# First block: convolution behind its projection, a kept normalized input, and the delta heads' norm by columns

## The chip, the cores and the metric

The kernel runs on one core of one Trainium2 chip. The metric is device time in microseconds of one execution of the whole program. The program is one launch; everything between the loading of the constants and the last store counts.

## The reference, cut to what matters

The program is two blocks of a network on 512 tokens of width 1024. The first block normalizes its input, projects it for two branches (gated delta rule and dilated attention), joins the branches and adds a sparse layer of experts. The second block does not change. What the change touches is the input's normalization and the delta branch:

```python
xn = rmsnorm(h, norm_mix[layer])
(dq, dk, dv, dz, da, db, aq, ak, av, gate_dn, gate_da) = split_columns(xn @ w_in[layer], IN_WIDTHS)
...
qkv = jax.nn.silu(centred_depthwise_conv(jnp.concatenate([q, k, v], axis=-1), conv_w))
q, k, v = split_columns(qkv, (DN_KEY_W, DN_KEY_W, DN_VAL_W))
q, k, v = l2norm(heads(q, DN_DK)), l2norm(heads(k, DN_DK)), heads(v, DN_DV)
...
o = rmsnorm(o, out_norm) * jax.nn.silu(z.reshape(bsz, s, DN_HEADS, DN_DV).astype(f32))
```

The convolution has four taps along the tokens, one weight per channel and tap. There are 12 channel tiles of 128 (four heads each of q, k, v), and the output norm runs over the 128 channels of each head.

## The kernel before, in words

Activations lie transposed: 128 channels on the partitions, the 512 tokens along the free axis, one tile per 128 channels. Matrix products in full precision are made of three passes with operands split into a high part (rounded to `fp32r`) and a low part (the rest). Each piece of work is a `stage`: a block in which every engine has its own list of instructions with semaphore waits, and which ends with a barrier of all engines (shown as L115). The semaphores of the stages come from a store of 132 (`Numbers.take`); when a stage wants more than are left, a barrier with a clearing is put ahead of it (L93). Before the change the store runs out ahead of the delta heads' norm: the stages up to the scan have taken 126, and `rmsnorm` wants 9.

The first block runs in this order. `dilated_attention` normalizes the input (`norm_split`, "norm_mix"), which gives a pair of high and low tiles `xn`, and keeps the reciprocal root in `k.mix_root`; it projects q, k and v of the attention and attends. `gated_delta` loads its parameters, then normalizes the input again (L1129, "norm_dn", `again=True`: the root is reused, the scaling and the splitting are not), projects q, k, v (`gemm` "dn_qkv", 12 tiles) and z ("dn_z", 4 tiles), and the gates (`raw_gates`). The next stage computes the decay gates in short instructions, and behind them on VectorE the convolution: three groups of four tiles, per tile one `tensor_scalar` (L1197) and three `scalar_tensor_tensor` (L1200), with ScalarE's SiLU (L1225) behind. Then come the norm of queries and keys by columns (L1230 to L1285: squares, one column sum per 128 tokens on TensorE, root and reciprocal on a few columns, spreading back by TensorE, scaling), the solve and the scan. At the end the delta heads are normalized with the general `rmsnorm` (L1298: squares, four sums of 512 tokens over a full matrix of ones, root and reciprocal on 4 x 512 columns, scaling), and a stage of its own multiplies by the gate z (L1303). `merge_branches` normalizes the input a third time (L1653).

In `gemm` SyncE fetches weight tiles into four slots as the low parts free them. ScalarE makes the high part of a unit's weights (L264) and evicts the tile before (`act`, L1132 for "dn_qkv"); VectorE makes the low part (L285), and a callback `dve` may do more with the evicted tile; TensorE runs the 24 products of a unit (L307 to L309) once its low part is there. High and low parts have two buffers, so a unit's split starts when the unit two before it is done. The first four tiles are unrolled, the other eight run in a hardware loop of four tiles per turn, where the tile's number is a register. The orders of ScalarE and VectorE for unit j are the split of j and then the eviction of j - 1.

Of the kernel before, what the change touches and what calls it, by code (L numbers as in the profile page):

```python
# [17 lines left out]
F32 = mybir.dt.float32  # L18
F32R = mybir.dt.float32r
# [4 lines left out]
P = 128  # L24
BANK = 512
D = 1024
T = 512
# [168 lines left out]
def gemm(k, name, ring, w, banks, plan, act=None, dve=None, then=None, pool=None):  # L196
# [16 lines left out]
    with stage(k, f"{name}_high", f"{name}_low", f"{name}_used", f"{name}_acted",  # L213
# [42 lines left out]
        def _(eng):  # L256
            def evict(tile, slot):
                eng.wait_ge(used, tile * pieces + pieces)
                act(tile, slot, slot * banks).then_inc(acted if dve else evicted, 1)

# [8 lines left out]
            if act:  # L269
                evict(tiles - 1, B - 1)  # L270

# [707 lines left out]
def dilated_attention(k, io, x, scale, out):  # L979
# [7 lines left out]
    with buffers(k) as sb:  # L987
# [5 lines left out]
        with buffers(k) as sb_x:  # L993
            xn = split_pair(sb_x, "xn", KD, T)
            norm_split(k, "norm_mix", x, T, scale, parts=xn, root=k.mix_root)
            with weight_ring(k) as ring:
                gemm(k, "da_q", ring, w_q, 1, [[(0, T, terms_of(xn, KD), True, True)]],
                     act=lambda t, s, b: nc.scalar.activation(q[:, t, :], ps[:, b, :], ACT.Copy,
                                                              scale=float(P) ** -0.5), then=w_k)
                gemm(k, "da_k", ring, w_k, 1, [[(0, T, terms_of(xn, KD), True, True)]],  # L1000
                     act=lambda t, s, b: nc.scalar.activation(kk[:, t, :], ps[:, b, :], ACT.Copy))


            with buffers(k) as sb2, stage(k, "dv_w0", "dv_w1", "dv_bias", "dv_high", "dv_low",
                                          "dv_products", "dv_evicted") \
                    as (block, w0, w1, biased, high, low, products, evicted):
                PARTS, HK = 4, KD // 4
                raw = sb2("raw", [P, 2, HK * BANK])
                hi = sb2("hi", [P, 2, HK * BANK], F32R)
                lo = sb2("lo", [P, 2, HK * BANK], F32R)  # L1010
                arrived = (w0, w1)

                @block.sync
                def _(sp):
                    for u in range(PARTS * G):
                        wait_from(sp, low, u - 1)
                        g, part_no = divmod(u, PARTS)
                        sp.dma_start(raw[:, u % 2, :],
                                     io["w_dav"][g, :, part_no * HK * BANK:(part_no + 1) * HK * BANK])\
                            .then_inc(arrived[u % 2], 16)  # L1020
                    sp.dma_start(bias[:, :], io["da_bias"]).then_inc(biased, 16)
                    sp.wait_ge(biased, 16)

                @block.tensor
                def _(pe):
                    for u in range(PARTS * G):
                        g, part_no = divmod(u, PARTS)
                        pe.wait_ge(low, u + 1)
                        for t in range(TB):
                            j = g * TB + t  # L1030
                            bank = j % 8
                            if part_no == 0:
                                wait_from(pe, evicted, j - 7)
                            tok = slice(t * P, (t + 1) * P)
                            for c in range(HK):
                                x_hi, x_lo = (piece[:, part_no * HK + c, tok] for piece in xn)
# [47 lines left out]
        attention(k, "da", units, P, G, 11 * P + P)  # L1084


def gated_delta(k, io, x, scale, out):

# [2390 lines left out]
```

## Time and profile before

| | us |
|---|---|
| median of three runs | 4513.05 (4511.41 to 4513.7) |
| the profiled execution, its own time | 4509.47 |
| span in its trace | 4507.7 |
| TensorE busy (share of the span) | 4128.6 (92%) |
| VectorE busy | 2209.9 (49%) |
| ScalarE busy | 1462.9 (32%) |
| GpSimd busy | 691.9 (15%) |

The difference between span and time is 1.8 us around the first and last instruction. Shares are averages over stages with different limits: in a projection TensorE is the limit, in a normalization it idles. The line of the chain of waits covers only the last stage, because barriers cut it; the useful views here are the busy time by stretches of the span and the timeline.

In the rows below PE is TensorE, PEld its weight loads, DVE VectorE, ACT ScalarE, POOL GpSimd, SP SyncE. A timeline row is start, length, engine, line, operation, output<-inputs, shape, count, and in brackets the idle time before and who ended it. PEclk is the granted clock of TensorE as a share of 2.4 GHz; its two levels are 1.00 and 0.50 (1.2 GHz).

### The profile page before, as it was taken

What the parts mean: (1) busy time and instruction counts of PE and PEld (TensorE: products, weight loads), DVE (VectorE), ACT (ScalarE), POOL (GpSimd) and SP (SyncE); (2) the same over time, 40 slices, a digit from 0 to 9 for tenths busy, and PEclk for the clock granted to TensorE, in tenths of its full rate; (3) what the DMA queues carried; (4) which work ended last, traced back from release to release, by engine and by line L of the source; (5) the groups of instructions that cost most, each with busy time, mean ns of one, the idle gap of its engine ahead of it and who ended that gap; (6) DMA issues with size and microseconds to landing.
All of it is one profiled execution on the core that took longest, in us unless ns stands there. A gap on an engine that the chain in (4) does not pass through costs nothing. (4 is left out here: it accounts for less than half of the span.)

```text
span 4507.7 us, 58825 instructions
## 1 busy us (share of the span) xinstructions
PE 4128.6 (92%) x23656; PEld 3514.4 (78%) x23656; DVE 2209.9 (49%) x4122; ACT 1462.9 (32%) x2359; POOL 691.9 (15%) x640
## 2 busy tenths in 40 slices
PE   6997578697999999999999989998999989999998
PEld 5776477475788888888888878777888878778998
DVE  2242443533678655477776545354333344454444
ACT  2232344222233333322222234273212124263222
POOL 0000043110077877000011000100000000000000
PEclk8998789898999999999999989899999999999999
DMA  2212000442366678887887611102211111103232
GB/s 96 80 50 85 0 1 1 145 154 75 119 141 147 133 155 193 249 274 263 267 266 262 239 56 58 51 2 71 66 61 65 61 49 62 68 2 100 93 98 75
DMA packets 257172, 499.62 MB, mean 111 GB/s; under 512 B 121936, under 2 KB 123856, under 8 KB 256144
## 3 DMA queue, kind: packets, MB, share of 16 engines
q1 hardware_dynamic: 205200, 445.51, 31.3%
q0 software_dynamic: 51712, 50.49, 5.2%
q8 instruction: 182, 2.98, 0.3%
q14 instruction: 78, 0.64, 0.0%
HBM read 426.57 MB, written 69.34 MB: 110 GB/s over the span
## 5 line engine op out<-in xcount | busy, mean ns | idle before, releaser
L456 PE MATMUL psum<-h_hi,w_hi 128*128 128x258 f32 (+2 forms) x2176 | 700.9, 322 | 46.5 <-DVE w_lo L422 26.3
L456 PE MATMUL psum<-h_lo,w_hi 128*128 128x258 f32 (+2 forms) x2176 | 695.3, 320 | 0.0
L456 PE MATMUL psum<-h_hi,w_lo 128*128 128x258 f32 (+2 forms) x2176 | 694.9, 319 | 0.0
L2122 DVE TENSOR_TENSOR ex_w_lo<-ex_raw,ex_w_hi 128x1024 fp32r<-128x1024 f32 x256 | 313.4, 1224 | 414.0 <-ACT ex_w_hi L1976 405.3
L1853 POOL DMA_INDIRECT gates<-gate,cell x256 | 443.4, 1732 | 320.7 <-DVE gate L2079 196.3
L456 PEld LDWEIGHTS psum<-h_hi,w_hi 128*128 128x128 f32 x2176 | 416.0, 191 | 85.7 <-issue 26.8
L456 PEld LDWEIGHTS psum<-h_lo,w_hi 128*128 128x128 f32 x2176 | 415.9, 191 | 32.5 <-issue 1.4
L456 PEld LDWEIGHTS psum<-h_hi,w_lo 128*128 128x128 f32 x2176 | 416.0, 191 | 29.4
L1976 ACT ACTIVATE ex_w_hi<-ex_raw 128x1024 fp32r<-128x1024 f32 x256 | 270.2, 1056 | 481.9 <-PE psum L1933 481.9
L1905 PE MATMUL psum<-xn_ffn_hi,ex_w_hi 128*128 128x512 f32 x1024 | 404.0, 395 | 4.2 <-DVE ex_w_lo L2122 4.2
L1906 PE MATMUL psum<-xn_ffn_lo,ex_w_hi 128*128 128x512 f32 x1024 | 399.6, 390 | 0.0
L1907 PE MATMUL psum<-xn_ffn_hi,ex_w_lo 128*128 128x512 f32 x1024 | 399.4, 390 | 0.0
L1931 PE MATMUL psum<-weighted,ex_w_hi 128*128 128x512 f32 x1024 | 398.3, 389 | 0.0
L1932 PE MATMUL psum<-weighted,ex_w_hi 128*128 128x512 f32 x1024 | 398.3, 389 | 0.0
L1933 PE MATMUL psum<-weighted,ex_w_lo 128*128 128x512 f32 x1024 | 398.3, 389 | 0.0
L422 DVE TENSOR_TENSOR w_lo<-w_raw,w_hi 128x1024 fp32r<-128x1024 f32 (+1 forms) x200 | 240.6, 1204 | 286.7 <-ACT w_hi L404 286.3
L404 ACT ACTIVATE w_hi<-w_raw 128x1024 fp32r<-128x1024 f32 (+1 forms) x200 | 206.6, 1033 | 343.9 <-PE psum L456 305.2
L456 PE MATMUL psum<-mixed_in_hi,w_hi 128*128 128x512 f32 (+1 forms) x720 | 257.6, 358 | 21.3 <-DVE mixed_in_lo L2993 17.5
L307 PE MATMUL psum<-xn_hi,w_hi 128*128 128x512 f32 x448 | 179.2, 400 | 104.2 <-DVE w_lo L285 104.2
L285 DVE TENSOR_TENSOR w_lo<-w_raw,w_hi 128x1024 fp32r<-128x1024 f32 (+1 forms) x96 | 108.8, 1136 | 332.5 <-ACT w_hi L264 332.3
L456 PE MATMUL psum<-mixed_in_lo,w_hi 128*128 128x512 f32 (+1 forms) x720 | 256.6, 356 | 0.0
L456 PE MATMUL psum<-mixed_in_hi,w_lo 128*128 128x512 f32 (+1 forms) x720 | 256.1, 356 | 0.0
(455 smaller groups left out, 7302.1 us busy)
## 6 DMA issues: line engine op xcount, KB each, us to landing
ex_raw<-in_peer_u SPq DMA_DIRECT2D x128, 512.0 KB
ex_raw<-in_peer_v SPq DMA_DIRECT2D x128, 512.0 KB
peer_qk<-in_w_mod SPq DMA_DIRECT2D x96, 512.0 KB, 5.0
gelus<-gelu SPq DMA_DIRECT2D x128, 256.0 KB
small<-gates POOLq DMA_DIRECT2D x128, 256.0 KB, 5.0
peer_qk<-gelus SPq DMA_DIRECT2D x128, 256.0 KB, 4.1
w_raw<-in_w_in SPq DMA_DIRECT2D x48, 512.0 KB, 3.3
w_raw<-in_w_gate SPq DMA_DIRECT2D x44, 512.0 KB, 3.2
```

Of the source, the lines that this page charges most:

```text
L404: nc.scalar.activation(ring.hi[:, n % 2, 0:width], raw_of(n), ACT.Copy)\
L422: nc.vector.tensor_tensor(ring.lo[:, n % 2, 0:width], raw_of(n), ring.hi[:, n % 2, 0:width].bitcast(F32), ALU.subtract).then_inc(s["low"], 1)
L456: last = nc.tensor.matmul(o, a, b, start=(begins and i == 0 and j == 0), stop=(ends and i == len(todo) - 1 and j == len(pairs) - 1))
L1853: nc.gpsimd.indirect_dma_start(cells, bass.IndirectOffsetOnAxis(ap=cell[:, t, j:j + 1], axis=0), gate[:, t, j:j + 1], None, compute_op=ALU ...
L1905: nc.tensor.matmul(o, a, xn[0][:, t, :], start=(t == 0), stop=False)
L1906: nc.tensor.matmul(o, a, xn[1][:, t, :], start=False, stop=False)
L1907: last = nc.tensor.matmul(o, b, xn[0][:, t, :], start=False, stop=(t == KD - 1))
L1931: nc.tensor.matmul(ps[:, bank, :], a, hi, start=(e == 0), stop=False)
L1932: nc.tensor.matmul(ps[:, bank, :], a, lo, start=False, stop=False)
L1933: last = nc.tensor.matmul(ps[:, bank, :], b, hi, start=False, stop=(e == P - 1))
L1976: nc.scalar.activation(w_hi[:, n % PARTS, :], raw[:, n % RAW, :], ACT.Copy)\
L2122: V.tensor_tensor(w_lo[:, n % PARTS, :], raw[:, n % RAW, :], w_hi[:, n % PARTS, :].bitcast(F32), ALU.subtract)\
```

## The change

Three things change, all in the first block.

- The pair `xn` is allocated once, at the right edge of SBUF, normalized in `dilated_attention` and handed on to `gated_delta`; the normalization "norm_dn" is gone, and the room is given back behind `raw_gates`.
- The convolution moves into the projection "dn_qkv" as its `dve` callback, one tile at a time, with a wait between its four instructions; SiLU follows on ScalarE, one tile later, as the new callback `late`. The gate stage loses both.
- `rmsnorm` "dn_norm" and the gating stage become one stage "dg", built like the norm of queries and keys: column sums per 128 tokens, root and reciprocal on 16 columns, spreading by TensorE. The product with z is taken on VectorE while the sums run, and the norm's weight and the spread root are applied together.

The diff, without the lines that are only indented anew:

```diff
-def gemm(k, name, ring, w, banks, plan, act=None, dve=None, then=None, pool=None):
+def gemm(k, name, ring, w, banks, plan, act=None, dve=None, then=None, pool=None, late=None):
...
             def evict(tile, slot):
                 eng.wait_ge(used, tile * pieces + pieces)
                 act(tile, slot, slot * banks).then_inc(acted if dve else evicted, 1)
+                if late and not (type(tile) is int and tile == 0):
+                    eng.wait_ge(evicted, tile)
+                    late(tile - 1)
...
             if act:
                 evict(tiles - 1, B - 1)
+            if late:
+                eng.wait_ge(evicted, tiles)
+                late(tiles - 1)
...
-            with buffers(k) as sb3:
-                xn = split_pair(sb3, "xn", KD, T)
-                norm_split(k, "norm_dn", x, T, scale, parts=xn, root=k.mix_root, again=True)
-                with weight_ring(k) as ring:
-                    gemm(k, "dn_qkv", ring, w_qkv, 1, [[(0, T, terms_of(xn, KD), True, True)]],
-                         act=lambda t, s, b: nc.scalar.activation(raw[:, t, LEFT:LEFT + T],
-                                                                  ps[:, b, :], ACT.Copy), then=w_z)
...
+            with weight_ring(k) as ring:
+                def convolve(t, s, b, eng, own):
+                    V = nc.vector
+                    last = V.tensor_scalar(mixed[:, t, :], raw[:, t, 0:T], cw[:, t, 0:1], None,
+                                           ALU.mult)
+                    for j in range(1, DN_CONV):
+                        last.then_inc(own, 1)
+                        eng.wait_ge(own, t * (DN_CONV - 1) + j)
+                        last = V.scalar_tensor_tensor(mixed[:, t, :], raw[:, t, j:j + T],
+                                                      cw[:, t, j:j + 1], mixed[:, t, :],
+                                                      ALU.mult, ALU.add)
+                    return last
+                gemm(k, "dn_qkv", ring, w_qkv, 1, [[(0, T, terms_of(xn, KD), True, True)]],
+                     act=lambda t, s, b: nc.scalar.activation(raw[:, t, LEFT:LEFT + T],
+                                                              ps[:, b, :], ACT.Copy), then=w_z,
+                     dve=convolve,
+                     late=lambda t: nc.scalar.activation(mixed[:, t, :], mixed[:, t, :], ACT.Silu))
...
+            raw_gates(k, xn, w_ab, ab_sb)
+            xn_room.close()
...
-                    for c0 in range(0, C, 4):
-                        for j in range(DN_CONV):
-                            for c in range(c0, c0 + 4):
...
-                    for c in range(C):
-                        act.wait_ge(convolved, c + 1)
-                        chain.mark(nc.scalar.activation(mixed[:, c, :], mixed[:, c, :], ACT.Silu))
...
-        rmsnorm(k, "dn_norm", out, H, T, normed_out[:, 0:H, :], k.ones, P, lambda t, part: one_col,
-                groups=[[h] for h in range(H)])
...
+            col = sb2("dg_cols", [P, H * TB])
+            sq, og = mixed[:, 0:H, :], mixed[:, H:2 * H, :]
+            @block.scalar
+            def _(act):
+                for h in range(H):
+                    nc.scalar.activation(sq[:, h, :], out[:, h, :], ACT.Square).then_inc(squared, 1)
+                act.wait_ge(meaned, 1)
+                nc.scalar.activation(col[:, :], col[:, :], ACT.Sqrt).then_inc(rooted, 1)
+            @block.tensor
+            def _(pe):
+                for h in range(H):
+                    pe.wait_ge(squared, h + 1)
+                    for t in range(TB):
+                        last = nc.tensor.matmul(ps[:, 0, h * TB + t:h * TB + t + 1],
+                                                sq[:, h, t * P:(t + 1) * P], k.ones[:, 0:1],
+                                                start=True, stop=True)
+                last.then_inc(summed, 1)
+                pe.wait_ge(inverted, 1)
...
+                        last = nc.tensor.matmul(ps[:, 1 + h, t * P:(t + 1) * P],
+                                                col[:, i:i + 1].broadcast_to([P, P]), k.ident,
+                                                start=True, stop=True)
+                    last.then_inc(spread, 1)
+            @block.vector
+            def _(dve):
+                for h in range(H):
+                    nc.vector.tensor_tensor(og[:, h, :], out[:, h, :], z[:, h, :], ALU.mult)\
+                        .then_inc(gated, 1)
...
+                nc.vector.reciprocal(col[:, :], col[:, :]).then_inc(inverted, 1)
...
+                    nc.vector.scalar_tensor_tensor(out[:, h, :], og[:, h, :], out_norm,
+                                                   ps[:, 1 + h, :], ALU.mult, ALU.mult)\
+                        .then_inc(done, 1)
...
+        with buffers(k) as sb2, ExitStack() as xn_room:
+            xn = split_pair(xn_room.enter_context(buffers(k, "right")), "xn", KD, T)
...
+            dilated_attention(k, io, xt, norm_mix, o_da, xn)
...
+                gated_delta(k, io, o_dn, xn, xn_room)
```

The new stage "dg" takes 8 semaphores in place of 10, and "norm_dn" with its 9 and one of the gate stage are gone.

## Rows read from the trace of the kernel before

**Rows 1.** Page, section 2: busy tenths of TensorE in 40 equal slices of the span.

```profile
PE   6997578697999999999999989998999989999998
```

**Rows 2.** Busy time of each engine in four stretches: length, engines, granted clock (PEclk), DMA.

```profile
484.50:490.00 5.50, 0.67 (x6) 0.32 (x4) 0.76 (x4) 4.17 (x8) 0.00 (x0) 0.82 0.00 1
...
492.00:524.00 32.00, 0.00 (x0) 0.00 (x0) 30.23 (x53) 9.88 (x17) 0.00 (x0) 0.50 0.00 0
...
531.00:538.60 7.60, 7.60 (x36) 7.56 (x36) 0.00 (x0) 0.00 (x0) 0.00 (x0) 0.50 0.00 0
...
787.00:800.00 13.00, 0.01 (x1) 0.00 (x0) 12.95 (x5) 1.40 (x3) 0.00 (x0) 0.68 0.00 0
```

**Rows 3.** Timeline (start, length in us) around the second normalization, VectorE and SyncE's queue.

```profile
363.67 2.08 DVE L605 SCALAR_TENSOR_TENSOR normed<-x,norms,mix_root 128x512 f32<-128x512 f32 x3 [7.79 <-PEq L115]
...
376.27 16.56 SPq L226 DMA_DIRECT2D w_raw<-in_w_dn  x7
```

**Rows 4.** Timeline of the gate stage's end and the stage behind it.

```profile
493.11 0.19 DVE L1190 TENSOR_TENSOR dn_beta_eg<-gate_tmp,dn_beta 128x32 f32<-128x32 f32 x1 [0.53 <-ACT dn_decay_all L1221]
...
521.20 2.62 ACT L1225 ACTIVATE dn_qkv<-dn_qkv 128x512 f32<-128x512 f32 x4 [7.29 <-DVE dn_qkv L1200]
...
524.15 4.26 ACT L1239 ACTIVATE l_sq<-dn_qkv 128x512 f32<-128x512 f32 x8 [0.34 <-PEq L115]
```

**Rows 5.** The convolution's two source lines: durations in ns, minimum/median/maximum.

```profile
L1197 DVE TENSOR_SCALAR dn_qkv<-dn_raw,dn_conv x12: 479/482/490, 493.3 to 514.3; 128x512 f32<-128x512 f32 x12
...
L1200 DVE SCALAR_TENSOR_TENSOR dn_qkv<-dn_raw,dn_conv,dn_qkv x36: 743/747/752, 495.0 to 522.4; 128x512 f32<-128x512 f32 x36
```

**Rows 6.** Timeline inside the delta projection, ScalarE and VectorE, two looped tiles and the last.

```profile
438.58 0.60 ACT L1132 ACTIVATE dn_raw<-psum 128x512 f32 x1 [3.89 <-PE psum L309]
...
439.07 1.05 ACT L264 ACTIVATE w_hi<-w_raw 128x1024 fp32r<-128x1024 f32 x1
...
440.15 1.23 DVE L285 TENSOR_TENSOR w_lo<-w_raw,w_hi 128x1024 fp32r<-128x1024 f32 x1 [4.21 <-ACT w_hi L264]
...
444.02 0.60 ACT L1132 ACTIVATE dn_raw<-psum 128x512 f32 x1 [3.89 <-PE psum L309]
...
449.36 0.60 ACT L1132 ACTIVATE dn_raw<-psum 128x512 f32<-128x512 f32 x1 [4.74 <-PE psum L309]
...
450.29 2.00 ACT L264 ACTIVATE w_hi<-w_raw 128x1024 fp32r<-128x1024 f32 x2 [0.33 <-PEq L115]
```

**Rows 7.** Timeline of VectorE inside one looped tile of the merge projection.

```profile
920.50 0.68 DVE L1667 TENSOR_TENSOR part<-sig,psum 128x512 f32<-128x512 f32 x1
...
921.22 0.69 DVE L1670 TENSOR_TENSOR part<-part 128x512 f32<-128x512 f32 x1
...
922.05 0.43 DVE L1673 CAST merged_hi<-part 128x512 f32 x1
```

**Rows 8.** Groups of ScalarE by line: the table load of the merge projection.

```profile
L1661 ACT ACT_TABLE_LOAD x1 | 1.3, 1283 | 0.0
```

**Rows 9.** Timeline from the scan's end to the merge's normalization.

```profile
780.49 0.69 DVE L1626 TENSOR_TENSOR o_dn<-o_dn,psum 128x512 f32<-128x512 f32 x1 [2.15 <-PE psum L1588]
...
782.63 2.19 ACT L528 ACTIVATE dn_qkv<-o_dn 128x512 f32<-128x512 f32 x4 [35.94 <-PEq L93]
...
803.80 2.29 DVE L1303 TENSOR_TENSOR o_dn<-dn_qkv,dn_z 128x2048 f32<-128x2048 f32 x1 [0.39 <-PEq L115]
...
806.68 2.08 DVE L605 SCALAR_TENSOR_TENSOR normed<-x,norms,mix_root 128x512 f32<-128x512 f32 x3 [0.60 <-PEq L115]
```

**Rows 10.** Timeline of the norm of the delta queries and keys.

```profile
524.83 13.81 PE L1254 MATMUL psum<-square,l_sq 128*128 128x1 f32 x64 [32.88 <-ACT l_sq L1239]
...
544.88 0.69 DVE L1282 SCALAR_TENSOR_TENSOR dn_qkv<-dn_qkv,psum 128x512 f32<-128x512 f32 x1 [0.21 <-PE psum L1261]
...
549.20 3.71 PE L1269 MATMUL psum<-square,dn_qkv 128*128 128x128 f32 x32 [0.78 <-DVE dn_qkv L1282]
```

More of the change, by code:

```diff
@@ L1063, in _ @@
-                @block.vector
-                def _(dve):
-                    for u in range(PARTS * G):
-                        dve.wait_ge(high, u + 1)
-                        nc.vector.tensor_tensor(lo[:, u % 2, :], raw[:, u % 2, :],
-                                                hi[:, u % 2, :].bitcast(F32), ALU.subtract)\
-                            .then_inc(low, 1)
+                            act.wait_ge(products, (g * PARTS + PARTS - 1) * TB + t + 1)
+                            nc.scalar.activation(v[:, t, g * BANK:(g + 1) * BANK],
+                                                 ps[:, j % 8, :], ACT.Copy).then_inc(evicted, 1)
@@ L1071, in dilated_attention @@
+            @block.vector
+            def _(dve):
+                for u in range(PARTS * G):
+                    dve.wait_ge(high, u + 1)
+                    nc.vector.tensor_tensor(lo[:, u % 2, :], raw[:, u % 2, :],
+                                            hi[:, u % 2, :].bitcast(F32), ALU.subtract)\
+                        .then_inc(low, 1)
         units = []
@@ L1084, in dilated_attention, with gated_delta @@
         attention(k, "da", units, P, G, 11 * P + P)
-def gated_delta(k, io, x, scale, out):
+def gated_delta(k, io, out, xn, xn_room):
     nc, ps = k.nc, k.ps
@@ L1301, in _ @@
             @block.vector
             def _(dve):
-                nc.vector.tensor_tensor(out[:, :, :], normed_out[:, 0:H, :], z[:, :, :], ALU.mult)\
-                    .then_inc(gated, 1)
-                dve.wait_ge(gated, 1)
+                for h in range(H):
+                    nc.vector.tensor_tensor(og[:, h, :], out[:, h, :], z[:, h, :], ALU.mult)\
+                        .then_inc(gated, 1)
+                dve.wait_ge(summed, 1)
+                nc.vector.tensor_scalar(col[:, :], ps[:, 0, 0:H * TB], 1.0 / P, EPS, ALU.mult,
+                                        ALU.add).then_inc(meaned, 1)
@@ new lines, in _ @@
+                dve.wait_ge(rooted, 1)
+                nc.vector.reciprocal(col[:, :], col[:, :]).then_inc(inverted, 1)
+                dve.wait_ge(gated, H)
+                for h in range(H):
+                    dve.wait_ge(spread, h + 1)
+                    nc.vector.scalar_tensor_tensor(out[:, h, :], og[:, h, :], out_norm,
+                                                   ps[:, 1 + h, :], ALU.mult, ALU.mult)\
+                        .then_inc(done, 1)
+                dve.wait_ge(done, H)
```

151 lines of the change are left out of this document (66 added, 85 removed).

## The prediction

> **What bounds the kernel now.** TensorE carries the kernel: in 40 slices of 112.7 us its busy digit is 9 almost everywhere [rows 1]. The weak digits are the first nine slices, up to about 1,000 us, where the first block runs. I therefore read that part by stretches and looked for those in which TensorE has nothing to do and another engine works alone; there the time of that engine is the time of the kernel. The stretch from 492 to 524 us is the largest: TensorE 0.00 us busy, VectorE 30.23 [rows 2]. From 787 to 800 us it is the same with VectorE 12.95. The third is the second normalization of the input, found in the timeline between the parameter loads and the first weight fetch of the delta projections [rows 3]. Inside a projection it is the other way round: TensorE works without a gap, and ScalarE and VectorE wait for it [rows 6]. So what is taken out of the three stretches comes off the end, and what is put under a projection is free as long as it fits there. Every stage ends in a barrier of all engines, so terms of different stages add.
>
> **Step 1: the second normalization goes.** Its first VectorE instruction stands at 363.67 us, directly behind the parameter loads; the first fetch of delta weights, held back by the stage's end, at 376.27 [rows 3]. The fetch moves to the former's place: -12.6 us. The weights' own latency, the split and TensorE's start at the low clock follow as before. Keeping the pair costs space alone: no instruction, no DMA. The recomputation in `merge_branches` stays.
>
> **Step 2: the convolution leaves the gate stage.** The last gate product ends at 493.11+0.19 = 493.30 us. Behind it come 12 multiplies and 36 multiply-adds, the last SiLU, and the squares of the next stage at 524.15 [rows 4]. Without them the squares start one stage change after 493.30. A change after a VectorE end takes 806.68-806.09 = 0.59 us [rows 9], one after a ScalarE end 450.29-449.96 = 0.33 [rows 6]. With 0.59: 524.15-493.89 = -30.3 us (ends 30.3 and 30.5). The column sums that follow ran at the low clock before (0.50, 531 to 538.6) and will again: TensorE has by then done nothing but tiny products since 484.5, and that stretch already ends at the low level [rows 2].
>
> **Step 3: the convolution inside the projection.** A tile's four instructions take 0.482 + 3x0.747 = 2.72 us [rows 5] with three links in which one waits for the other. In the merge projection's loop a linked instruction with fixed addresses began 921.22-(920.50+0.68) = 0.04 us after its predecessor's end, one with a register address 922.05-(921.22+0.69) = 0.14 [rows 7]. That a link can hide the address is open; I take 0.04 (it is how the last, unlooped tile runs) and keep 0.14 as the other end: 2.84 to 3.14 us. Does it fit? Count from the start of a tile's eviction; the next one is 444.02-438.58 = 5.44 us later [rows 6], and TensorE's next unit begins about 0.2 us before that, at 5.24. The eviction ends at 0.60, the convolution at 3.48; behind it on VectorE waits the low half of the next weights, 1.23 us, which now ends at 4.7 (before: 440.15+1.23-438.58 = 2.80). So 0.5 us of cover is left, 0.2 with the longer links. On ScalarE the SiLU of the tile before (2.62 us for four [rows 4]) comes between the eviction and the next high half: that half ends near 2.2 instead of 439.07+1.05-438.58 = 1.54, ahead of the convolution. What SiLU waits for, the previous tile's convolution, ended about 2 us earlier. A table load for SiLU belongs to the first tiles: in the merge loop a sigmoid stood among copies with a single load for all eight tiles [rows 8]; at the 1.28 us of that row the high half would still be ready before VectorE is. The weight fetches of SP wait for the low halves and move 1.9 us later, with four slots of 5.44 us in hand. Price in steady state: nothing, VectorE's slack being the cover. If the cover is gone, the wait falls on every second tile only (a late tile moves the clock of the next one back): with 0.28 us, twice the longer link, before each of the four instructions the low half is 0.5 us late, and 4 of the 8 looped tiles pay, +1.9 us. I take 0.
>
> The last tile has no cover. Its eviction ended at 449.96, and the next stage's split began at 450.29 [rows 6]. Now 0.04 + 2.84 of convolution, 0.04 and 0.65 of SiLU come between: **+3.6 us** (3.5 to 4.0).
>
> **Step 4: the delta heads' norm.** Before: scan's last addition ends at 780.49+0.69 = 781.18; the next normalization starts at 806.68 [rows 9]. After, from 781.18: a stage change, 0.59 (the semaphore clearing that made it 1.45 here, 782.63-781.18, moves behind the new stage, where the semaphores run out instead: 116+8 fit into 132, 9 more don't); first square to first column sum 524.83-524.15 = 0.68 [rows 4, 10]; so the sums begin at 782.45. They are 16 sums of two passes each. A pass takes 3.71/32 = 0.116 us at the high clock, 13.81/64 = 0.216 at the low one [rows 10]. The gating products (4 x 0.69) lie beside them on VectorE, the square root's table load beside them on ScalarE. Which clock holds is the question. TensorE worked until 780.5. After earlier work of other kinds the clock stayed at 2.4 GHz for another 4.7 us (0.68 over the 13 us from 787) or 3.5 us (0.82 over the 5.5 us from 484.5), then went to 1.2 [rows 2]. In the middle, at 784.6, some 19 passes are done; 13 more at 0.216 end at 787.6 with the pipeline's tail. From the sums' end (524.83+13.81 = 538.64) to the end of the fourth scaled head the norm of the delta keys, built the same way, took 544.88+0.69-538.64 = 6.93 [rows 10]: end at 794.5. With the change of stage and the clearing, 1.45, the next normalization starts at 796.0: **-10.7 us**. Ends: the clock holds throughout, 13 x 0.1 = 1.3 us less on the sums and about 1.5 on the spreading (15 passes of its first two heads), -13.5; it is low from the first sum, 19 x 0.1 = 1.9 us more, -8.8.
>
> Here a rule speaks against my middle. In this trace uninterrupted column sums left the clock where it was: 7.60 us busy out of 7.60 at 0.50 [rows 2]. The Trainium skill (TensorE: Matmul & The Clock Gate, Part 1: The HAM clock gate) says that the throttled state is the default and that activity releases it; taken by its words the sums count as activity and hold the clock, and step 4 would be -13.5 us. I follow the row.
>
> **Sum.** -12.6 -30.3 +3.6 -10.7 = -50.0 us. Against the profiled execution's own 4509.47 us that is 4459.5; the median of the three runs, 4513.05, stands 3.6 us above it. The prediction is made on the median: 4463.0.
>
> **Rivals.**
> (a) VectorE becomes the bound of the projection. For it: cover of 0.2 to 0.5 us in 5.44, and addresses from registers on three operands, which no row here shows together. Against it: the merge loop's links. With 0.28 per instruction 4464.9; with twice that the low half is 1.6 us late on 4 tiles, 4469.4.
> (b) The clock holds through the new norm stage, as in the far end of step 4: 4460.2. The rule above is the reason to keep it.
> (c) The clock is down from the stage's first sum; the two intervals of rows 2 differ by 1.2 us, and a third may be shorter than either: 4464.9.
> (d) Slower. One mechanism, in the delta projection: the convolution with register addresses takes far longer than the same instructions with fixed ones, and TensorE's wait before a unit grows to the 3.5 us after which the clock fell in rows 2. That is the case from 0.64 + x + 1.23 = 5.24 + 3.5, x = 6.9 us per tile. Then units run at half the clock, 10.9 us instead of 5.44: 11 x 5.4 = +60 us, and the uncovered tail is 4.1 longer: 4463 + 64 = 4527. Against it: x is 2.84 by rows 5, and a register address cost 0.1 us in rows 7.
> That the change doesn't do what it says: only the normalization could be meant to vanish twice, and the second copy is plainly left in place; it is not in the sum.
>
> **Chances.** Forecast 0.62, (a) 0.15, (b) 0.08, (c) 0.10, (d) 0.02, something unseen 0.03. What a measurement of this kernel can tell from no change is about 0.2%, 9 us. All but (d) and a part of the unseen lie 43 us or more below: faster 0.96, same 0.02, slower 0.02. The range runs from (b) on the profiled execution's own level (4509.47-52.8 = 4456.7) to the far end of (a) with a microsecond of spread: 4456 to 4470.
>
> **What would show it.** Right: SP's first fetch of the delta weights near 363.7; 48 convolution instructions between the low halves, unit spacing still 5.44 us, TensorE idle before a unit only at the stage's start; the split of the next stage 3.6 us further behind the last eviction; no VectorE stretch of 30 us, with the key squares about 0.6 us after the last gate product; in the new norm stage reciprocals of 16 columns in place of 13 us, the clock falling inside the sums, and 14.8 us from the scan's end to the merge's normalization in place of 25.5. Wrong: low halves that end after 5.24 and TensorE waiting for them (step 3), a stage change dearer than 0.6 (steps 1 and 2), sums at one clock throughout (step 4).

## The result, and the profile after

The changed kernel takes 4471.12 us (median of four runs, 4466.18 to 4474.31) against 4512.57 for the kernel before in the same session (4511.41 to 4513.7): ratio 0.9906, 95% interval 0.9893 to 0.9918. It is faster by 41.4 us where 50.0 were forecast, and stands 1.1 us above the range. Its profiled execution took 4471.2 us with a span of 4469.4.

In the profiled pair all of the difference lies ahead of the merge: its normalization starts at 767.84 us in place of 806.68 [rows 9], 38.84 earlier, and the span is 38.3 shorter. So the account can be made up to that point, by stretches between marks that both traces have. The last column is the change that was forecast; the column "both phases" is an experiment told below.

| stretch, up to | before | changed | both phases | forecast change |
|---|---|---|---|---|
| the parameter loads | 356.89 | 361.91 | 356.95 | 0 |
| first fetch of delta weights | 19.38 | 6.64 | 6.79 | -12.6 |
| first eviction of dn_raw | 13.2 | 13.5 | 14.4 | 0 |
| last eviction of dn_raw | 59.9 | 62.9 | 61.8 | 0 |
| first eviction of dn_z | 10.7 | 14.9 | 14.4 | +3.6 |
| last eviction of dn_z | 16.3 | 16.8 | 16.3 | 0 |
| end of the last gate product | 17.0 | 18.5 | 18.5 | 0 |
| key squares | 30.85 | 0.55 | 0.57 | -30.3 |
| end of the scan | 257.0 | 257.4 | 257.5 | 0 |
| the merge's normalization | 25.50 | 14.67 | 14.68 | -10.7 |
| sum | 806.68 | 767.84 | 761.80 | -50.0 |

Times are in us, each counted from the mark in the line above. Each of the four terms that had a price came out within 0.2 us of it (the tail, read from its own rows below, is 3.5 of the +4.2 in its line); the loss is in the lines that were forecast at 0, and in the rest of the tail's line. First the answer to [rows 4]: the timeline of the changed kernel where the gate stage ends (start, duration, engine, line, operation).

```profile
495.04 0.19 DVE L1206 TENSOR_TENSOR dn_beta_eg<-gate_tmp,dn_beta 128x32 f32<-128x32 f32 x1 [0.53 <-ACT dn_decay_all L1222]
495.78 1.15 ACT L1237 ACTIVATE l_sq<-dn_qkv 128x512 f32<-128x512 f32 x2 [0.77 <-PEq L115]
```

The 30 us of VectorE alone are gone; one stage change of 0.55 us is left. The new norm stage, in answer to [rows 9], in the timeline from the scan's last addition on:

```profile
752.48 0.69 DVE L1664 TENSOR_TENSOR o_dn<-o_dn,psum 128x512 f32<-128x512 f32 x1 [2.15 <-PE psum L1626]
753.53 2.19 ACT L1305 ACTIVATE dn_qkv<-o_dn 128x512 f32<-128x512 f32 x4 [34.85 <-PEq L115]
...
754.22 4.52 PE L1314 MATMUL psum<-square,dn_qkv 128*128 128x1 f32 x32 [1.77 <-ACT dn_qkv L1305]
...
759.23 0.25 DVE L1336 RECIPROCAL dg_cols<-dg_cols 128x16 f32<-128x16 f32 x1 [0.28 <-ACT dg_cols L1307]
...
764.53 1.64 DVE L1340 SCALAR_TENSOR_TENSOR o_dn<-dn_qkv,dn_small,psum 128x512 f32<-128x512 f32 x2 [0.43 <-PE psum L1322]
767.84 0.75 DVE L611 SCALAR_TENSOR_TENSOR normed<-x,norms,mix_root 128x512 f32<-128x512 f32 x1 [1.67 <-PEq L93]
```

The reciprocal of 16 columns takes 0.25 us in place of the 13 us of [rows 2]; the stage change is 0.36 and the semaphore clearing (1.67 with the change) stands behind the stage, as forecast. Beside it the clock, by the windows view (length, TensorE busy, granted clock):

```profile
755.20:756.20 1.00, 1.00 (x11) 1.00 0.00 0
756.20:757.20 1.00, 1.00 (x10) 0.88 0.00 0
757.20:758.20 1.00, 1.00 (x7) 0.50 0.00 0
```

It falls from its high level to its low one inside the sums, while TensorE has no gap.

The last tile's tail, by the timeline of ScalarE and VectorE, in answer to the end of [rows 6]:

```profile
444.99 0.60 ACT L1147 ACTIVATE dn_raw<-psum 128x512 f32<-128x512 f32 x1 [4.54 <-PE psum L315]
...
446.15 2.32 DVE L1141 SCALAR_TENSOR_TENSOR dn_qkv<-dn_raw,dn_conv,dn_qkv 128x512 f32<-128x512 f32 x3
...
448.50 0.63 ACT L1150 ACTIVATE dn_qkv<-dn_qkv 128x512 f32<-128x512 f32 x1 [2.40 <-DVE dn_qkv L1141]
449.45 2.00 ACT L267 ACTIVATE w_hi<-w_raw 128x1024 fp32r<-128x1024 f32 x2 [0.32 <-PEq L115]
```

The split follows 3.86 us behind the eviction's end in place of 0.33: +3.5.

What the forecast did not have is, for the most part, in the first line of the table. The loads of the parameters and the first fetch of delta weights, in answer to [rows 3], by SyncE's queue in the kernel before and then in the changed one:

```profile
356.89 0.33 SPq L1118 DMA_DIRECT2D dn_conv<-in_dn_conv  x1
```

```profile
361.91 0.33 SPq L1122 DMA_DIRECT2D dn_conv<-in_dn_conv  x1
...
368.55 7.80 SPq L226 DMA_DIRECT2D w_raw<-in_w_dn  x6
```

The loads start 5.02 us later, and nothing that the diff was meant to touch lies ahead of them except the pair's place. The evictions of a projection show where this comes from (count, duration, first and last start); da_q of the kernel before, then of the changed kernel, then its dn_z:

```profile
L998 ACT ACTIVATE da_q<-psum x12: 597/600/600, 51.9 to 111.7; 128x512 f32 x8, 128x512 f32<-128x512 f32 x4
```

```profile
L1002 ACT ACTIVATE da_q<-psum x12: 597/599/599, 51.2 to 112.8; 128x512 f32 x8, 128x512 f32<-128x512 f32 x4
...
L1152 ACT ACTIVATE dn_z<-psum x4: 597/597/598, 459.9 to 476.7; 128x512 f32<-128x512 f32 x4
```

59.8 us from first to last became 61.6: 5.60 us per tile of 24 products in place of 5.44, in the very first projection, which has no convolution, no SiLU and the same instructions as before. Each product takes 0.16/24 us, some 7 ns, more. Over the 12 tiles of the queries, the 12 of the keys and the 8 units of the value projection (5.60 us apart too, for 5.44), 0.16 us each make 5.1, which is the delay. What the diff changed there is the address: the pair was moved from a place between other buffers to the right end of the memory. Counted per partition in bytes, in the two programs as built, its high half begins at 212960, the attention's high weight half at 175616; before, they began at 159232 and 208384. The high half thus starts 32 bytes off a 64-byte line, where it started on one before.

### The profile page after: what moved, and what is told of

It is laid out like the page before. It is cut to its first block and busy times, and to the rows that moved or that the text cites. A ratio compares the mean times of both kernels' runs of the same rounds, so it can differ in the third digit from the quotient of the medians.

```text
span 4469.4 us, 58951 instructions
## 1 busy us (share of the span) xinstructions
PE 4147.3 (93%) x23712; PEld 3524.2 (79%) x23712; DVE 2185.8 (49%) x4107; ACT 1453.4 (33%) x2347; POOL 681.8 (15%) x636
```

## The experiments

**First four: is it the place, and is it the 64-byte line?** One run moves both copies in the kernel before by 8 floats, with 8 more behind them so that the rest keeps its place within 64 bytes:

```diff
+            sb_x("shift_a", [P, RIGHT_EDGE])
             xn = split_pair(sb_x, "xn", KD, T)
+            sb_x("shift_b", [P, RIGHT_EDGE])
```

> The kernel before, with both split copies of the normalized input moved by 8 floats (32 bytes per partition); everything else stays in its place modulo 64 bytes. Placement theory (a pair that starts 32 bytes off a 64-byte line slows every product that reads it, 5.62 us per tile of 24 products in place of 5.44, as in the changed kernel's dn_z): about 12 + 12 tiles of the first attention, its value projection, 12 + 4 tiles of the delta projections and the raw gates, some 40 x 0.18 + 2 = 9 us more than before, about 4521.5, with evictions of dn_z 5.62 apart. Rival 'right end' (it is the far end of the memory that is slow, not the 32 bytes): 4512.6, evictions 5.44 apart. Rival 'other work' (the kept pair is innocent, the late SiLU and convolution slow the products): also 4512.6.

Measured: 4523.24 us, ratio 1.0021 (1.0011 to 1.0032), and da_q at the changed kernel's pace:

```profile
L1000 ACT ACTIVATE da_q<-psum x12: 597/598/599, 52.5 to 114.1; 128x512 f32 x8, 128x512 f32<-128x512 f32 x4
```

So the address alone, with no other part of the change, makes the products slow: 61.6 us, and 9.8 us more in all (4513.41 for the kernel before in that session). The right end and the other work are out as the sole causes. The second and third run put the pair on a 64-byte line, and off it again, at the right end:

```diff
-            xn = split_pair(xn_room.enter_context(buffers(k, "right")), "xn", KD, T)
+            right = xn_room.enter_context(buffers(k, "right"))
+            right("edge_xn", [P, RIGHT_EDGE])
+            xn = split_pair(right, "xn", KD, T)
```

> The changed kernel with 8 floats (32 bytes) set aside at the right end, so that the kept pair starts on a 64-byte line; nothing else moves. Placement theory: the 9 us come back, about 4462 against 4471.1, dn_z evictions 5.44 apart, the start of the parameter stage back at about 357 us from 361.9. What would be left of the miss is the wait of the convolution loop, about 1 us. Rivals 'right end' and 'other work': 4471, 5.62.

> Control to the run with 32 bytes: 64 bytes are set aside at the right end, so the kept pair moves twice as far and is again 32 bytes off a 64-byte line. Placement theory: as the changed kernel, 4471, dn_z evictions 5.62 apart. If any move away from the very end of the memory helps: about 4462.

Measured: 4479.24 and 4473.74 us. Both are slow, the one on the 64-byte line too, whose evictions these are:

```profile
L1002 ACT ACTIVATE da_q<-psum x12: 597/597/598, 51.7 to 113.3; 128x512 f32 x8, 128x512 f32<-128x512 f32 x4
...
L1152 ACT ACTIVATE dn_z<-psum x4: 597/597/598, 459.3 to 476.1; 128x512 f32<-128x512 f32 x4
```

My theory in this form is wrong. (Why the first of the two is another 8 us above the changed kernel isn't shown: its profiled execution, 4472.90 us, was the lowest of its five.) The fourth run, which also moved the delta stage's buffers (8 floats behind the small parameters), rested on it:

> As the run with 32 bytes at the right end, and the buffers of the delta stage (key norm, chunk products, solve, scan), which begin 32 bytes off a 64-byte line in both kernels, are put on one too, by 8 floats behind the small parameters. Placement theory: the rows of the delta stage hold some 1,300 products of 128 columns that stream one of these; at up to 7 ns each where TensorE is the bound (some 60 percent of the 240 us) up to 5 us less, about 4457 to 4462; if small products don't stream fast enough to feel it, 4462 as the run with 32 bytes.

It took 4472.36 us, ratio 0.9909 (0.9894 to 0.9924): nothing was gained on the changed kernel.

**A second theory: the two operands' relative offset.** What the fast places had in common was found by taking the addresses of the moving operand (here the pair, 512 columns per product) and of the stationary one (the weight halves, 128 columns) modulo 512, below called their phases: equal in every projection of the kernel before (0 and 0, 64 and 64), unequal in each slow case. The first run of this theory, as an edit to the run with 32 bytes:

```diff
-            right("edge_xn", [P, RIGHT_EDGE])
+            right("edge_xn", [P, 120])
```

> The first four runs leave this: the place of the pair matters (32 bytes slowed the kernel before), but a 64-byte start alone does not mend the changed kernel. In the kernel before the pair and the weight halves begin at the same offset within 512 bytes, in all projections; in all the slow ones they do not. Phase theory (a product is fast where the moving and the stationary operand have the same offset within 512 bytes, slow otherwise). Here 480 bytes are set aside at the right end of the changed kernel: the pair has the phase of the first attention's weights, and is 64 bytes off that of the delta projections' weights. Phase theory: evictions of da_q and da_k 5.44 apart (59.8 from first to last in place of 61.6), those of dn_z still 5.6 apart; some 5 us less, about 4466. Absolute theory (the pair's own address within 512 bytes decides): both fast, about 4462. Rival 'right end': neither, 4471.

The next run adds, ahead of the delta projections' weight ring:

```diff
+            sb2("ring_pad", [P, 112])
             with weight_ring(k) as ring:
```

> As the run before it, and 448 bytes more are set aside ahead of the delta projections' weights, so that these too have the pair's phase. Phase theory: dn_z evictions 5.44 apart as well, about 4462 to 4463; the convolution's loop then has less cover and should wait 0.2 to 0.5 us on every second tile. Rival 'right end': 4471.

And the kernel before, with the first of the two shifts kept and the second left out, so that pair and weights move together:

> The kernel before with the pair and everything behind it, the weight halves among them, moved together by 8 floats (32 bytes). Phase theory: as the kernel before, 4513, evictions 5.44 apart, since the two move together. Absolute theory: as with the pair alone moved, 4523.

Measured: 4471.50, 4463.91 and 4512.89 us (ratios 0.9908, 0.9894 and 1.0001, the last 0.9992 to 1.0010). The evictions of the attention-phase run:

```profile
L1002 ACT ACTIVATE da_q<-psum x12: 597/600/600, 52.5 to 112.3; 128x512 f32 x8, 128x512 f32<-128x512 f32 x4
...
L1152 ACT ACTIVATE dn_z<-psum x4: 597/598/598, 456.9 to 473.7; 128x512 f32<-128x512 f32 x4
```

and of the run with both phases:

```profile
L1002 ACT ACTIVATE da_q<-psum x12: 597/600/600, 52.0 to 111.8; 128x512 f32 x8, 128x512 f32<-128x512 f32 x4
...
L1153 ACT ACTIVATE dn_z<-psum x4: 597/598/598, 454.3 to 470.6; 128x512 f32<-128x512 f32 x4
```

Inside one kernel da_q is fast (59.8) and dn_z slow (16.8 over three tiles, 5.60 each), just as the offsets are equal in the one and not in the other; with both equal both are fast (16.3, 5.43). The kernel before does not mind 32 bytes if the weights go along. The right end plays no part: the pair lies there in both runs. In the profiled pair the parameter loads start 5.0 us earlier than in the changed kernel, and the merge's normalization 6.0 us (767.84 there):

```profile
356.95 0.33 SPq L1122 DMA_DIRECT2D dn_conv<-in_dn_conv  x1
```

```profile
761.80 2.08 DVE L611 SCALAR_TENSOR_TENSOR normed<-x,norms,mix_root 128x512 f32<-128x512 f32 x3 [1.67 <-PEq L93]
```

This is the price of the pair's place in one execution of each; between the medians it is 7.2 us.

The attention-phase run shows why the whole program's time is a coarse instrument here: its dn_z ends 3.0 us earlier than the changed kernel's, its total is no better. Of the 3.0 us, 2.5 are lost again between the key squares and the end of the scan, where the two kernels have the same code: 259.9 us against 257.4, at a granted clock of 0.86 and 0.87. Over all profiled executions this stretch took 256.1 to 260.1 us. Behind the merge's normalization all kernels run the same instructions, yet over the profiled executions that part, from the start of that normalization's last instruction to the end of the span, took 3689.7 to 3696.8 us. In most of them the difference lies in one stretch (the run with 64 bytes and the one with 256, told below, are 5.5 and 3.3 us shorter ahead of it). In the run with both phases, and then in the one told next, the first update of `gla_entry` and the first product with `v_na`:

```profile
L2438 DVE SCALAR_TENSOR_TENSOR gla_entry<-gla_entry,gla_edges,psum x88: 268/275/282, 2842.0 to 3909.3; 128x64 f32<-128x64 f32 x88
...
L890 PE MATMUL psum<-probs_t,v_na x432: 272/273/324, 2900.5 to 3970.5; 128*64 128x128 f32 x144
```

```profile
L2443 DVE SCALAR_TENSOR_TENSOR gla_entry<-gla_entry,gla_edges,psum x88: 270/275/282, 2842.8 to 3913.8; 128x64 f32<-128x64 f32 x88
...
L895 PE MATMUL psum<-probs_t,v_na x432: 272/273/324, 2904.8 to 3975.8; 128*64 128x128 f32 x144
```

58.5 us in the one, 62.0 in the other. Over the stretch from 2750 to 3000 us the granted clock was 0.96 and 0.94. I therefore read parts of a microsecond from marks in the first block that stand next to each other, and the totals only for their sign.

**The loop of the convolution.** With the products fast again, the projection with the convolution takes 61.8 us from first to last eviction, where 59.9 stood before. The evictions in the kernel before, in the changed one and in the run with both phases:

```profile
L1132 ACT ACTIVATE dn_raw<-psum x12: 597/599/602, 389.5 to 449.4; 128x512 f32 x8, 128x512 f32<-128x512 f32 x4
```

```profile
L1147 ACT ACTIVATE dn_raw<-psum x12: 597/598/600, 382.1 to 445.0; 128x512 f32 x8, 128x512 f32<-128x512 f32 x4
```

```profile
L1148 ACT ACTIVATE dn_raw<-psum x12: 598/599/603, 378.1 to 439.9; 128x512 f32 x8, 128x512 f32<-128x512 f32 x4
```

The timeline of TensorE in the run with both phases, and of VectorE at the same place:

```profile
400.30 0.50 PE L313 MATMUL psum<-xn_hi,w_hi 128*128 128x512 f32 x1 [0.47 <-DVE w_lo L291]
```

```profile
397.43 0.75 DVE L1142 SCALAR_TENSOR_TENSOR dn_qkv<-dn_raw,dn_conv,dn_qkv  x1 [0.19 <-DVE dn_qkv L1142]
398.36 0.75 DVE L1142 SCALAR_TENSOR_TENSOR dn_qkv<-dn_raw,dn_conv,dn_qkv  x1 [0.18 <-DVE dn_qkv L1142]
399.03 1.22 DVE L291 TENSOR_TENSOR w_lo<-w_raw,w_hi 128x1024 fp32r<-128x1024 f32 x1
400.85 0.49 DVE L1137 TENSOR_SCALAR dn_qkv<-dn_raw,dn_conv  x1 [0.60 <-ACT dn_raw L1148]
```

TensorE waits 0.47 us for the low half, which ended at 400.25. A link with register addresses costs 0.18 to 0.19 us, and the low half stands behind three of them. The first instruction of a tile, too, starts later than the sum had it: in the last line 0.28 us behind the end of its eviction (399.97 and 0.60), where the unlooped tiles show 0.03. The remedy to try is order: VectorE takes the low half first, then the convolution of the tile whose eviction has just ended, and ScalarE applies SiLU two tiles back.

```diff
-                if late and not (type(tile) is int and tile == 0):
-                    eng.wait_ge(evicted, tile)
-                    late(tile - 1)
+                if late and not (type(tile) is int and tile < 2):
+                    eng.wait_ge(evicted, tile - 1)
+                    late(tile - 2)
...
+                    if late and not (first and j < 2):
+                        evict(i * B + j - 2, (j - 2) % B)
-                    if dve:
+                    if dve and not late:
                         evict_behind(i, j, first, evict)
```

> As the run with both phases, and the order of the convolution is another: VectorE takes the low half of the next weights first and then the convolution of the tile whose eviction has just ended, and ScalarE splits before it applies the late SiLU of two tiles back. Theory (the loop waits because the convolution stands between the high half and the low half): the waits of TensorE before the units go, dn_qkv 59.9 from first to last eviction, 1 to 2 us less than the run with both phases, about 4461; if the wait is not VectorE's: equal to it.

Measured: the loop as expected, the total not. dn_raw's evictions go from 378.9 to 438.8, 59.9 us, and no wait of TensorE on a low half is left; VectorE now has slack ahead of each low half:

```profile
408.34 1.23 DVE L292 TENSOR_TENSOR w_lo<-w_raw,w_hi 128x1024 fp32r<-128x1024 f32 x1 [1.02 <-ACT w_hi L267]
409.48 0.48 DVE L1142 TENSOR_SCALAR dn_qkv<-dn_raw,dn_conv  x1
410.14 0.75 DVE L1147 SCALAR_TENSOR_TENSOR dn_qkv<-dn_raw,dn_conv,dn_qkv  x1 [0.18 <-DVE dn_qkv L1142]
```

So the wait was VectorE's, worth 1.9 us. But the total is 4468.44, not 4461. In this kernel's profiled execution the stretch shown above was the long one, the stretch from the key squares to the end of the scan took 260.1 us, not 257.5, and the first tile of dn_z came 15.3 us behind the last eviction of dn_raw, not 14.4.

**How fine is the period?** Edge of 56 floats and ring pad of 16, so that the offsets are 256 bytes apart in the attention and 128 in the delta projections:

> One look at how far apart the two phases may be. As the run with both phases, but the pair starts 256 bytes off the first attention's weights and 128 bytes off the delta projections' weights (both modulo 512). If 512 bytes is the period: both slow, da_q 61.6 from first to last eviction, dn_z evictions 5.6 apart. If it is 256: da_q 59.8, dn_z 5.6. If it is 128 or less: 59.8 and 5.44.

Measured (one execution, 4462.92 us):

```profile
L1002 ACT ACTIVATE da_q<-psum x12: 597/600/600, 51.4 to 111.2; 128x512 f32 x8, 128x512 f32<-128x512 f32 x4
...
L1153 ACT ACTIVATE dn_z<-psum x4: 597/597/598, 455.8 to 472.6; 128x512 f32<-128x512 f32 x4
```

59.8 and 16.8: 256 apart is as good as equal, 128 is nearly as bad as 32 (5.57 us per tile against 5.60). By this one execution the period is 256 bytes.

**The tail under the next projection.** The last tile's convolution and SiLU are left out of dn_qkv's stage and put behind the second low half, and the third split, of dn_z's:

```diff
+                    if tail and first and j == 1:
+                        tail[0](eng, own).then_inc(own, 1)
...
+                    if tail and first and j == 2:
+                        eng.wait_ge(own, DN_CONV)
+                        tail[1]()
```

> As the run with the low half first, and the convolution and SiLU of the last tile go under the dn_z projection (behind its second low half, and behind its third split). Theory (the tail is uncovered work of one tile, and the longer gap is why the clock stands low at the start of dn_z): 3.5 us between the last eviction of dn_raw and the first split of dn_z go, and 0 to 1 us more on the first tile of dn_z; 10.6 us from the last dn_raw eviction to the first of dn_z, as before the change, in place of 14.4 to 15.3; 4 us less than the run with the low half first, and the merge's normalization starts at about 757 to 758 us (761.8 with both phases alone). If the gap is set by the weights or by the stage itself: no change.

Measured: 4462.82 us, ratio 0.9887 (0.9872 to 0.9902), 5.6 less than with the low half first alone. The gap between the last eviction and the split, by ScalarE's timeline:

```profile
438.98 0.60 ACT L1161 ACTIVATE dn_raw<-psum 128x512 f32<-128x512 f32 x1 [4.22 <-PE psum L325]
439.47 1.14 ACT L1158 ACTIVATE dn_qkv<-dn_qkv 128x512 f32<-128x512 f32 x2
440.93 2.00 ACT L268 ACTIVATE w_hi<-w_raw 128x1024 fp32r<-128x1024 f32 x2 [0.32 <-PEq L115]
```

Two older SiLUs (1.14 us) still stand there, so 2.5 of the 3.5 us went. From the last eviction of dn_raw to the first of dn_z it is 12.3 us, not the 10.6 that I had expected: 1 us is the SiLUs, the rest the clock, at 0.50 from 442 to 448. The merge's normalization starts 50.7 us earlier than before by its last instruction (764.4 in place of 815.1; 776.3 in the changed kernel), so in the first block this version beats the changed kernel by 11.9 us, of which 1.3 lie between the key squares and the end of the scan, where the code is the same. In the total it shows 8.3, and against the run with both phases nothing that the intervals can tell (0.9887 and 0.9894), because its later part was the longest of all: from that last instruction to the end of the span 3696.8 us, against 3693.1 in the changed kernel and 3691.4 in the run with both phases.

**Two parts by themselves.** Step 4 alone, put into the kernel before (the new stage in place of `rmsnorm` and the gating stage):

> The kernel before with step 4 alone: the delta heads' norm by columns with the gate inside, all else as before. Theory (the terms of the prediction add, and step 4 is worth what its rows show): 10.7 to 10.8 us less than before, about 4501.6, scan's end to the merge's normalization 14.7 us in place of 25.5. If the gain depends on the other parts: another number.

Measured: 4501.78 us, ratio 0.9977 (0.9968 to 0.9986): 10.1 us less, as expected within the interval. In its profiled execution, though, the scan's end is followed by the merge after 16.3 us, not 14.7, a gain of 9.2 us and not 10.8:

```profile
782.16 0.69 DVE L1664 TENSOR_TENSOR o_dn<-o_dn,psum 128x512 f32<-128x512 f32 x1 [2.15 <-PE psum L1626]
784.34 2.50 DVE L1330 TENSOR_TENSOR dn_qkv<-o_dn,dn_z 128x512 f32<-128x512 f32 x4 [1.49 <-PEq L93]
...
799.16 1.42 DVE L605 SCALAR_TENSOR_TENSOR normed<-x,norms,mix_root 128x512 f32<-128x512 f32 x2 [0.58 <-PEq L115]
```

Here the semaphore clearing stands ahead of the stage (1.49 us) and not behind it. The two stage changes add up to the same, but the sums begin 1.1 us later behind the scan, fewer of them come before the clock falls, and they take 5.53 us in place of 4.52.

Last, the run with both phases, with the convolution back in the gate stage (steps 2 and 3 undone):

> The run with both phases with steps 2 and 3 undone: the convolution and its SiLU stand in the gate stage again, the projections have none. Theory: +30.3 us in the gate stage, -3.5 us of the last tile's tail, -1.9 us of waits in the projection's loop (59.9 from first to last eviction in place of 61.8), 0 to -2.5 us of clock behind the shorter gap: about +23 to +25 on 4463.9, so 4487 to 4489. If the loop's longer spacing does not come from the convolution, the 61.8 stays.

Measured: 4489.38 us, ratio 0.9949 (0.9935 to 0.9962), 25.5 above the run with both phases and 0.4 over what was expected. dn_raw's evictions take 59.9 us again (378.2 to 438.1), the split follows the last one without a tail, and the key squares start at 514.1 behind a gate product that ends at 483.3:

```profile
438.06 0.60 ACT L1148 ACTIVATE dn_raw<-psum 128x512 f32<-128x512 f32 x1 [4.74 <-PE psum L315]
438.99 2.00 ACT L267 ACTIVATE w_hi<-w_raw 128x1024 fp32r<-128x1024 f32 x2 [0.33 <-PEq L115]
```

By the last instruction of the merge's normalization the two kernels stand 24.2 us apart (794.5 and 770.3). So moving the convolution is worth 24 us, not 30. Of the difference 1.9 us lie in the loop, 2.4 between the last eviction of dn_raw and the first of dn_z (14.4 against 11.9), and 1.6 from dn_z to the last gate product (18.5 against 17.0). This last part does not come with the moved convolution each time: the run with the low half first and the one with the hidden tail, which have it moved as well, take 17.0 there.

## Why the prediction was wrong, by its own steps

The step that failed is in step 1: "Keeping the pair costs space alone: no instruction, no DMA." The part about instructions is true, and the conclusion is not. To keep the pair means to put it somewhere else, and the new place had another offset against the weight halves; every product of the projections that read the pair became some 7 ns longer, in stages that I had no reason to look at, since their code did not change. It cost 5.0 us ahead of the parameter loads and, with what the delta projections lost, 6.0 us at the merge (7.2 between the medians). With the offsets equal, and nothing else changed, the kernel takes 4463.9 us where I had said 4463.0. That close agreement is partly luck: up to the merge this run is 44.9 us ahead of before, not 50.0, and its later part happened to be short.

Step by step:

- **Step 1**, the second normalization: forecast -12.6, measured -12.74 from the parameter loads to the first fetch. Right, apart from the sentence above. TensorE's start did not quite follow as before: in the run with both phases the granted clock stood at 0.50 up to 5.8 us behind the first product, in the kernel before up to 3.4, and the first eviction of dn_raw came 1.1 us later.
- **Step 2**, the gate stage: -30.3, measured -30.3; a stage change of 0.55 us for a forecast of 0.59.
- **Step 3**, the loop: forecast 0, rival (a) +1.9. The rival was right: with the products fast again the loop lost 1.9 us, on every second of the looped tiles as the rival had it (0.77, 0.36, 0.50 and 0.34 us). The term that I sized wrongly is the link: 0.04 us taken, 0.14 as the far end; measured 0.18 to 0.20 in all three and 0.28 before the first instruction (0.68 and 0.41 where a turn of the loop begins). So a tile's convolution takes 3.3 us, the low half ends 5.30 us behind the start of the eviction in place of 4.7, and the cover is gone. (The cover itself was shorter than I took it: in the kernel before the next unit begins 0.30 us ahead of the eviction, not 0.2, so it ended at 5.14.) That the price agrees is in part luck: the rival had 0.28 before all four instructions. The unlooped tiles do run at 0.04, as said. The table load came once, at the second tile, and is hidden. In the changed kernel itself only some 1.1 us of it showed: 62.9 against 61.8, the pace of da_q in the run with 64 bytes, whose offset is that of the changed kernel's dn_raw. The slower products lengthened the unit that covers VectorE, and one loss hid a part of the other.
- **Step 3**, the tail: +3.6, measured +3.5. What I left out is its sequel. The gap also meets TensorE's clock. In the kernel before, the clock stood at 1.00 until 453 us and fell behind the first product of dn_z (452.65); in the run with both phases it stands at 0.50 from 445 to 449 us, with the first product at 446.75. From the last dn_raw eviction to the first of dn_z the change measured +4.2 and +3.7 us.
- **Step 4**: -10.7, measured -10.83, 14.67 us from the scan's end to the merge for a forecast of 14.8. The sum came out because its errors cancel: 4.52 us for the sums where 5.15 were forecast and 0.36 for the stage change where 0.59 were, but 7.43 from the sums' end to the last scaled head for 6.93 and 1.67 for the end of the stage with the clearing for 1.45. The clock fell inside the sums, as in the forecast's middle: about 4.5 us behind the scan's last product, where [rows 2] had given 3.5 and 4.7. The Trainium skill (TensorE: Matmul & The Clock Gate, Part 1: The HAM clock gate) says that activity releases the throttle. Taken by these words the sums would have held the clock; this trace doesn't agree: it fell while TensorE was busy 1.00 us out of 1.00. The key sums behind the gate stage did not lift it either: 0.50 from 500 to 510 us of the changed kernel, busy throughout.

Rival (d), a convolution so long that the clock halves in the projection, did not come: its tile takes 3.3 us, not 6.9. What remains is 1.5 us in the raw gates: their 24 products ran at a clock of 1.00 before, at 0.77, 0.50 and 0.88 in three successive stretches of 2 us in the changed kernel, and at 1.00 again in the run with the low half first. Over all profiled executions the stretch from dn_z to the last gate product took either 18.5 us, each time with the low clock among these products, or 17.0 without. The kernel before with the pair alone moved belongs to the former; the run with offsets of 256 and 128 bytes and the one with the hidden tail, in which the convolution is moved, to the latter. So neither the slow products nor the moved convolution decides it alone; what does stays open.

## What to carry to other kernels

A buffer that moves is an edit to every instruction that reads it. Before a change of lifetime is priced at "space alone", compare the addresses of the moved operand and of what TensorE reads beside it, before and after, and read one untouched stage of the new trace first: if its pace has changed, the cause is not in the code that you edited. And work put under a loop's cover should go behind what the next unit waits for, not ahead of it; here that order alone was worth 1.9 us.

## What was not expected of the hardware

A product of 512 columns whose moving operand and stationary operand start at the same offset modulo 256 bytes took 0.227 us in a steady stream of 24 (5.44 us), and 0.233 (5.60 us) when they did not. With the pair as the moving operand, differences of 64, 96, 128, 160, 192 and 224 bytes modulo 256 gave 5.57 to 5.62 us. In the value projection the pair is the stationary operand, and there 32 and 96 bytes gave 5.60 but 64 only 5.49 (in the runs with 32 bytes at the right end). Steps other than multiples of 32 were not tried, nor one half of the pair or of the weights alone, so which of the reads collide is open. A link between dependent VectorE instructions cost 0.04 us with fixed addresses and 0.18 to 0.20 us in the loop, with register addresses, while the instructions themselves were as long as before (0.49 and 0.75 us). And stretches with the same code differed by some 4 us between these kernels, with the granted clock: 256.1 to 260.1 us from the key squares to the end of the scan (0.88 and 0.86), and 58.4 to 62.2 us in the stretch of the second block.
